# A hybrid decoder step on one core: the order of 32 attention units, small ones first and then large and small in turn

## The chip, the cores and the metric

The kernel runs on one core of a Trainium2 chip. The metric is the device time of one execution in microseconds. The kernel before took 1853.89 us, the median of three runs (1848.98 to 1856.36). The traces come from one profiled execution of it.

## The reference, cut to what matters

One decoder layer is computed for a prompt of 512 rows and for 8 sample sequences of 4 rows, with shared weights: a modulated norm, one wide input projection, three mixers (A, B, C) whose outputs are gated by SiLU paths, an output projection and a gated residual. The change touches only the attention of A and C over the prompt. For the prompt, A is attention of 8 heads (two key heads) in three branches over the keys up to the query: compressed keys, selected blocks and a window. With 512 rows all blocks are selected, so the last two are plain causal attention over two different key sets. C is attention of 4 heads over the keys that an indexer kept (a mask here).

```python
s_c = einsum(q, kc) * scale + bias;  p_c = masked_softmax(s_c);  o_c = p_c @ vc   # compressed, 31 keys
s_s = einsum(q, k_s) * scale + bias; p_s = masked_softmax(s_s);  o_s = p_s @ v_s  # selected blocks
s_w = einsum(q, kw) * scale + bias;  p_w = masked_softmax(s_w);  o_w = p_w @ vw   # window
o = g0 * o_c + g1 * o_s + g2 * o_w           # g: sigmoid gates, one per query row and head
mixed = concat(o_a * silu, o_b * silu, o_c * silu);  y = x + gate * (mixed @ w_out)
```

## The kernel before, in words

The program has five stages, separated by waits of all engines on each other: the sample's compression keys and the modulation, the input projection, the prompt attention, the sample attention, the output projection. The order of the work on each engine is the order in which its instructions are written; there is no planner in this stage. Semaphores tie the engines together.

The prompt attention is a list `units` (L639) of 48 entries: 32 for A (4 query tiles of 128 rows, 8 heads) and then 16 for C (4 query tiles, 4 heads). Query tile i sees i + 1 key tiles of 128, so a unit (A, i, h) has i + 1 key tiles in the two wide branches and 8i + 7 compressed keys. Before, A's units go by query tile: the eight units of tile 0, then tile 1, 2 and 3.

Each engine walks the list as a pipeline, and step n of its loop touches several units:

- TensorE (L1775): `qk(n)`, the scores of the three branches (L1729 compressed, L1730 selected, L1731 window; L1733 for C) into banks 6, 0 and 1; `turn_p(n-2)`, which transposes the probabilities (L1746 window into bank 4, L1747 compressed into bank 5, L1749 selected into bank 3); `pv(n-3)`, the products with the values (L1765 compressed, L1767 window, L1769 selected; L1772 for C).
- VectorE (L2791): `scores(n)`, which adds the bias, takes the maximum and writes the scores to one of three buffers SP (L2359, a helper; L2747 negates the maxima); `norm(n-1)`, which scales the probabilities by the gates over the sums (L2762 to L2768); `take_win(n-2)`, which copies the transposed window part out of banks 5 and 4 (L2779, L2780); `gated(n-3)`, which multiplies the output into the SiLU path in the buffer mix (L2788).
- ScalarE (L2288): `exps(n)`, the three exponentials (L2278); `take_slc(n-2)`, which copies the transposed selected part out of bank 3 (L2286).

The waits that matter: `qk(u)` waits until `scores(u-1)` has read the banks (q_s); `scores(u)` waits for `qk(u)` (q_ps) and, for its buffer, for the transposes of u-3 (q_t); `exps(u)` follows `scores(u)`, and `norm(u)` follows `exps(u)`; `turn_p(u)` waits for `norm(u)` (q_p) and for both copies of u-1 (q_ta of ScalarE, q_td of VectorE), since all units share banks 3, 4 and 5; `pv(u)` waits for the copies of u and for `gated(u-2)`.

The bias of A and C lies in a buffer of 512 columns for each of 12 heads, and comes in four transfers of 128 columns, one for each further key distance, issued in order from SyncE's queue at the stage's start (L1072) together with the SiLU paths (L1074, L1075, L1078). Unit (A, i, 0) waits for the transfer i (L2738, L2739). The SiLU paths of A are waited for at the first `gated` of A, those of C at the first of C. Loads of the next stage are released when all of A's qk, scores and outputs are done (`NUA` = 32 counts, L1102, L1107, L1276).

All the matmuls of this stage are of 32-bit operands and issue as two instructions for a product and one for a transpose.

Of the kernel before, what the change touches and what calls it, by code (L numbers as in the profile page):

```python
# [42 lines left out]
QT = T // P  # L43
# [8 lines left out]
AH, KVH, G = 8, 2, 4  # L52
CH = 4
# [118 lines left out]
class Count:  # L172
# [13 lines left out]
    def link(self, ins):  # L186
        self(ins)
        self.wait()


def build(nc, I, O):
# [3 lines left out]
    with ExitStack() as ctx:  # L195
# [17 lines left out]
        def region(start):  # L213

            pos = [start]

            def place(name, rows, words, dt=F32):
                t = sb(name, rows, words, dt, at=pos[0])
                pos[0] += 4 * (-(-words // 8) * 8)
                assert pos[0] <= 229344, (name, pos[0])  # L220
                return t
            return place, pos
# [94 lines left out]
        pq, _ = region(iq_at)  # L317
# [12 lines left out]
        smp, _ = region(base_free)  # L330
# [9 lines left out]
        keep, _ = region(free_at + 12 * 1024)  # L340
# [34 lines left out]
        second, _ = region(big0 + 4 * KD * TT)  # L375
# [41 lines left out]
        ou, _ = region(base_free)  # L417
# [131 lines left out]
        at_sem, at_need = (at_in, w1q_in[2], w1q_in[3], wa_in[0]), (16, 48, 48, 32 * (3 * D // 512) + 16)  # L549
# [86 lines left out]
        assert max(ix_slot) < J0  # L636
        early_rounds = [j for j in range(J0 + 10, njobs) if j < normT[0] or (j in normT and (j - normT[0]) % 3 != 2)]
        assert len(early_rounds) == EARLY_ROUNDS
        units = [("A", i, h) for i in range(QT) for h in range(AH)] + [("C", i, h) for i in range(QT) for h in range(CH)]  # L639
        NUA = QT * AH  # L640


# [170 lines left out]
        for p in range(3, NPOS):  # L813
            if p in ada_slots:
                n = ada_slots.index(p)
# [1534 lines left out]
        def _(v):  # L2350
# [7 lines left out]
            def ttr(out, a, b, acc):  # L2358
                return V.tensor_tensor_reduce(out=out, in0=a, in1=b, scale=1.0, scalar=FLOOR, op0=ALU.add, op1=ALU.max, accum_out=acc)  # L2359
# [220 lines left out]
            for j, (kind, b, t, c) in enumerate(jobs):  # L2580
# [27 lines left out]
                if j in ix_slot:  # L2608
                    s = ix_slot[j]
                    i = s[1]  # L2610
                    nk = P * (i + 1)
                    if s[0] == "dots":
                        _, i, h, n = s
# [30 lines left out]
                if j in staged_set:  # L2644
                    n = staged.index(j)
                    if n >= 4:
                        v.wait_ge(st_out[n % 4], 16 * (n // 4))
                        i = staged[n - 4]
# [24 lines left out]
                elif kind in ("vslc", "vwin"):  # L2673
                    x = 0 if kind == "vslc" else CW
                    V.tensor_copy(vnat3[:, t, x:x + CW] if t < QT else vN[:, x:x + CW], bk[0:w, 0:CW]).then_inc(m_free, 1)
                else:
# [4 lines left out]
                    elif kind in ("cq", "aq"):  # L2681
                        n = normT.index(j)
# [21 lines left out]
                    else:  # L2704
                        n = silj.index(j)
# [26 lines left out]
            def scores(u):  # L2732
                grp, i, h = units[u]
                nk = P * (i + 1)
                s, a = SP_[u % 3], 16 * (u % 4)
                off = 384 - P * i
                if (grp, h) == ("A", 0):
                    v.wait_ge(at_sem[i], at_need[i])  # L2738
                v.wait_ge(q_ps, u + 1)  # L2739
                if u >= 3:  # L2740
                    v.wait_ge(q_t, u - 2)
                if grp == "A":
                    n = 8 * i + 7
                    ttr(s[:, 1024:1024 + n], bank[6][:, 0:n], b3[:, h, off + 31:off + 31 + 16 * (n - 1) + 1:16], as_[:, a:a + 1])
                    ttr(s[:, 0:nk], bank[0][:, 0:nk], b3[:, h, off:off + nk], as_[:, a + 1:a + 2])
                    link(ttr(s[:, 512:512 + nk], bank[1][:, 0:nk], b3[:, h, off:off + nk], as_[:, a + 2:a + 3]))
                    V.tensor_scalar(as_[:, a + 3:a + 6], as_[:, a:a + 3], -1.0, None, ALU.mult).then_inc(q_s, 1)  # L2747
                else:
                    if i == 0:
                        link(ttr(s[:, 0:nk], bank[0][:, 0:nk], b3[:, 8 + h, off:off + nk], as_[:, a + 1:a + 2]))  # L2750
                    else:
                        link(V.tensor_tensor(s[:, 0:nk], bank[0][:, 0:nk], b3[:, 8 + h, off:off + nk], ALU.add))
                        link(ttr(s[:, 0:nk], s[:, 0:nk], maskC[:, MOFF[i]:MOFF[i] + nk], as_[:, a + 1:a + 2]))
                    V.tensor_scalar(as_[:, a + 4:a + 5], as_[:, a + 1:a + 2], -1.0, None, ALU.mult).then_inc(q_s, 1)
# [27 lines left out]
            def gated(u):  # L2782
                grp, i, h = units[u]
                v.wait_ge(q_o, u + 1)
                if (i, h) == (0, 0):
                    v.wait_ge(mx_in if grp == "A" else mxc_in, 16)
                m = mix3[:, h if grp == "A" else 12 + h, P * i:P * (i + 1)]
                V.tensor_tensor(m, bank[(7, 2)[u % 2]][:, 0:P], m, ALU.mult).then_inc(q_m, 1)  # L2788

            NU = len(units)  # L2790
            for n in range(NU + 3):  # L2791
                if n < NU:
                    scores(n)
                if 0 <= n - 1 < NU:
                    norm(n - 1)
                if 0 <= n - 2 < NU:
                    take_win(n - 2)
                if 0 <= n - 3 < NU:
                    gated(n - 3)
# [140 lines left out]
```

## Time and profile before

| | us |
|---|---|
| median of three runs | 1853.89 |
| the profiled execution, its own time | 1852.89 |
| its span, first to last instruction | 1851.2 |
| prompt attention, A and C, in the span | about 1210 to 1385 |

| engine | busy in the span | busy in 1210 to 1385 (175 us) |
|---|---|---|
| TensorE | 1702.7 us (92%) | 161.06 |
| VectorE | 1078.4 us (58%) | 137.45 |
| ScalarE | 663.8 us (36%) | 74.55 |

Times in the rows below count from the first instruction of the span. A timeline row gives the start, the duration, the engine, the line and the operation, with the tiles that it writes and reads; "x2" at its end means two such instructions merged, and in brackets stands how long the engine sat idle before, and what ended that. Durations of matmuls are modelled and overlap the next one, so differences of start times are used for TensorE. A row of the windows view gives a stretch, its length, the busy time (and count) of TensorE's matmuls, its weight loads, VectorE, ScalarE and GpSimd, then the granted clock of TensorE (1.00 is 2.4 GHz, 0.50 is 1.2 GHz) and the share and rate of the DMA engines.

### The profile page before, as it was taken

To read this page: it belongs to the slowest core of one execution; us is meant where nothing else is said; L and a number is where in the kernel's file an instruction comes from. 1 tells how busy PE (TensorE), PEld (TensorE's weight loads), DVE (VectorE), ACT (ScalarE), POOL (GpSimd) and SP (SyncE) were. 2 spreads that over 40 slices of the span, in tenths; PEclk is the share of its full clock that TensorE was granted. 3 is DMA by queue.
4 is the path that set the end of the run, shared out by engine and by line. 5 is a ranking of instruction groups with operands and counts; after the bars stand their busy time and mean duration, and the time that the engine had idled before them with its cause. 6 is when DMAs were issued, how large, how long until landed. Compare 5 with 4: busy or idle time off the path is not lost.

```text
span 1851.2 us, 35188 instructions
## 1 busy us (share of the span) xinstructions
PE 1702.7 (92%) x13549; PEld 1493.7 (81%) x13549; DVE 1078.4 (58%) x2125; ACT 663.8 (36%) x1349; POOL 222.2 (12%) x412
## 2 busy tenths in 40 slices
PE   5899989999899989999999999989987778689996
PEld 3888878889898878988999999967764444489996
DVE  5666586556443566444567783778779766152331
ACT  4555565555712222233223321135434333240110
POOL 1000000000001001333000000030010254600000
PEclk9999999999899999999999999979999877689998
DMA  9978786996522322467562333290037698734330
GB/s 245 268 218 225 211 217 191 287 268 191 148 74 69 108 62 88 126 187 215 155 195 71 87 105 81 70 302 15 27 113 214 182 308 240 218 116 140 122 112 26
DMA packets 280834, 291.41 MB, mean 157 GB/s; under 512 B 33493, under 2 KB 241862, under 8 KB 278861
## 3 DMA queue, kind: packets, MB, share of 16 engines
q1 hardware_dynamic: 238689, 210.82, 40.2%
q0 software_dynamic: 20000, 62.03, 10.2%
q10 hardware_dynamic: 21978, 16.30, 3.2%
q8 instruction: 108, 1.77, 0.4%
q14 instruction: 59, 0.48, 0.1%
HBM read 272.74 MB, written 29.14 MB: 163 GB/s over the span
## 4 chain that ended last, share of the span: by engine, by line
PE 76%; DVE 6%; issue 5%; DMA 5%; SPq 4%; ACT 2%; ACTq 1%; POOL 1%; POOLq 0%; DVEq 0%
PE bank L1652 6%; PE bank L1654 6%; PE bank L1653 6%; PE bank L1404 4%; PE bank L1405 4%; PE bank L1406 4%; PE bank L1952 4%; PE bank L1954 4%; PE bank L1953 3%; PE bank L1696 3%; PE bank L1382 3%; PE bank L1697 3%; PE bank L1698 3%; PE bank L1355 2%; DMA hw_raw<-in_w_in_dram 2%
## 5 line engine op out<-in xcount | busy, mean ns | idle before, releaser
L1652 PE MATMUL bank<-h_lo,hw_hi 128*128 128x272 f32 x1024 | 306.6, 299 | 0.9 <-DVE hw_lo L2578 0.9
L1654 PE MATMUL bank<-h_hi,hw_hi 128*128 128x272 f32 x1024 | 296.8, 290 | 0.0
L1653 PE MATMUL bank<-h_hi,hw_lo 128*128 128x272 f32 x1024 | 295.4, 289 | 0.0
L1404 PE MATMUL bank<-w1hi,xl 128*128 128x256 f32 x768 | 226.3, 295 | 6.3 <-DVE hraw L2456 3.9
L1405 PE MATMUL bank<-w1lo,xh 128*128 128x256 f32 x768 | 218.3, 284 | 0.0
L1406 PE MATMUL bank<-w1hi,xh 128*128 128x256 f32 x768 | 218.0, 284 | 0.0
L1652 PEld LDWEIGHTS bank<-h_lo,hw_hi 128*128 128x128 f32 x1024 | 193.5, 189 | 13.0 <-issue 12.2
L1653 PEld LDWEIGHTS bank<-h_hi,hw_lo 128*128 128x128 f32 x1024 | 193.9, 189 | 1.5 <-issue 1.0
L1654 PEld LDWEIGHTS bank<-h_hi,hw_hi 128*128 128x128 f32 x1024 | 193.3, 189 | 0.0
L2408 DVE TENSOR_TENSOR xd<-bank,xd 128x256 f32<-128x256 f32 (+1 forms) x256 | 90.3, 413 | 139.9 <-ACT xd L2026 139.4
L2578 DVE TENSOR_TENSOR hw_lo<-hw_raw,hw_hi 128x1024 fp32r<-128x1024 f32 x64 | 78.2, 1221 | 144.2 <-ACT hw_hi L2165 121.6
L1952 PE MATMUL bank<-mix_lo,wo_hi 128*128 128x272 f32 x512 | 150.4, 294 | 5.8 <-DVE mix_lo L2879 5.8
L1404 PEld LDWEIGHTS bank<-w1hi,xl 128*128 128x128 f32 x768 | 148.0, 193 | 8.5 <-issue 6.9
L1954 PE MATMUL bank<-mix_hi,wo_hi 128*128 128x272 f32 x512 | 148.9, 291 | 0.0
L1405 PEld LDWEIGHTS bank<-w1lo,xh 128*128 128x128 f32 x768 | 148.2, 193 | 0.4
L1953 PE MATMUL bank<-mix_hi,wo_lo 128*128 128x272 f32 x512 | 148.0, 289 | 0.0
L1406 PEld LDWEIGHTS bank<-w1hi,xh 128*128 128x128 f32 x768 | 148.0, 193 | 0.0
L1696 PE MATMUL bank<-pw_hi,h_lo 128*128 128x256 f32 x448 | 130.2, 291 | 0.0
L1697 PE MATMUL bank<-pw_lo,h_hi 128*128 128x256 f32 x448 | 127.5, 285 | 0.0
L1698 PE MATMUL bank<-pw_hi,h_hi 128*128 128x256 f32 x448 | 126.7, 283 | 0.0
L2413 DVE TENSOR_TENSOR xl<-xd,xh 128x512 fp32r<-128x512 f32 (+1 forms) x192 | 120.8, 684 | 2.2
L2031 ACT CAST xh<-xd 128x512 fp32r<-128x512 f32 (+1 forms) x192 | 113.3, 618 | 17.3 <-DVE xd L2408 14.7
(425 smaller groups left out, 3499.9 us busy)
## 6 DMA issues: line engine op xcount, KB each, us to landing
wa<-in_w_ada_dram SPq DMA_DIRECT2D x48, 1024.0 KB, 7.8
hw_raw<-in_w_in_dram SPq DMA_DIRECT2D x64, 512.0 KB, 4.0
xnat<-in_cache_a_kv_dram SPq DMA_DIRECT2D x248, 128.0 KB, 6.9
pw_raw<-in_w_in_dram SPq DMA_DIRECT2D x16, 1024.0 KB, 7.6
vr<-in_cache_a_kv_dram POOLq DMA_DIRECT2D x128, 128.0 KB, 5.8
wo<-in_w_out_dram SPq DMA_DIRECT2D x8, 2048.0 KB, 11.8
w1c<-in_a_cmp_w_dram SPq DMA_DIRECT2D x16, 512.0 KB, 6.7
kn<-in_cache_a_kv_dram SPq DMA_DIRECT2D x64, 128.0 KB, 3.0
```

The lines of the kernel that those rows point to most:

```text
L1404: mm(o, lo, wh, start=at, stop=False, skip_group_check=True)
L1405: mm(o, hi, wl, start=False, stop=False, skip_group_check=True)
L1406: last = mm(o, hi, wh, start=False, stop=end, skip_group_check=True)
L1652: mm(o, wh, hl[:, k, tc], start=(k == 0), stop=False)
L1653: mm(o, wl, hh[:, k, tc], start=False, stop=False)
L1654: last = mm(o, wh, hh[:, k, tc], start=False, stop=(k == KD - 1))
L1696: mm(o, hl[:, k, tc], wh, start=(k == 0), stop=False)
L1697: mm(o, hh[:, k, tc], wl, start=False, stop=False)
L1698: last = mm(o, hh[:, k, tc], wh, start=False, stop=(k == KD - 1))
L1952: mm(o, wh[:, k, :], ml[:, k, cols], start=(k == 0), stop=False)
L1953: mm(o, wl[:, k, :], mh[:, k, cols], start=False, stop=False)
L1954: last = mm(o, wh[:, k, :], mh[:, k, cols], start=False, stop=(k == KD - 1))
```

## The change

The units of A get another order. First come six small units (query tiles 0 and 1): two of tile 0, one of tile 1, two of tile 0, one of tile 1. Then the large units, the eight of tile 3 and then the eight of tile 2, alternate with the ten small ones that are left (four of tile 0, six of tile 1); the last six large ones of tile 2 stand alone. C's units follow as before. With numbers from 0: units 0, 1, 3, 4, 7, 9, 11, 13 are of tile 0; 2, 5, 15, 17, 19, 21, 23, 25 of tile 1; 6, 8, ..., 20 of tile 3; 22, 24 and 26 to 31 of tile 2. VectorE waits for the bias transfers up to the largest tile seen so far: unit 0 for the first, unit 2 for the second, unit 6 for the third and fourth. The first `gated` of A and of C is found by the unit's number.

```diff
-        units = [("A", i, h) for i in range(QT) for h in range(AH)] + [("C", i, h) for i in range(QT) for h in range(CH)]
+        small = [("A", i, h) for i in (0, 1) for h in range(AH)]
+        large = [("A", i, h) for i in (3, 2) for h in range(AH)]
+        units = small[0:2] + [("A", 1, 0)] + small[2:4] + [("A", 1, 1)]
+        small = [u for u in small if u not in units]
+        while large:
+            units += large[0:1] + small[0:1]
+            large, small = large[1:], small[1:]
+        units += [("C", i, h) for i in range(QT) for h in range(CH)]
+        tiles_ready = [max(i for _, i, _ in units[0:n + 1]) + 1 for n in range(len(units))]
...
-                if (grp, h) == ("A", 0):
-                    v.wait_ge(at_sem[i], at_need[i])
+                for x in range(tiles_ready[u - 1] if u else 0, tiles_ready[u]):
+                    v.wait_ge(at_sem[x], at_need[x])
...
-                if (i, h) == (0, 0):
+                if u == 0 or u == NUA:
                     v.wait_ge(mx_in if grp == "A" else mxc_in, 16)
```

## Rows read from the trace of the kernel before

**Rows 1.** Windows view of A's stretch, three parts.
```profile
1225.49:1240.66 15.17, 15.17 (x61) 12.64 (x61) 9.81 (x64) 5.24 (x28) 3.79 (x7) 0.50 1.05 393
1240.66:1243.20 2.54, 2.54 (x10) 2.00 (x9) 0.40 (x3) 0.00 (x0) 2.22 (x6) 0.51 1.01 197
1243.20:1340.00 96.80, 96.16 (x596) 73.55 (x594) 81.30 (x383) 46.27 (x168) 2.95 (x6) 1.00 0.11 31
```
**Rows 2.** Timeline of TensorE, one step among four-tile units at full clock.
```profile
1323.51 0.30 PE L1729 MATMUL bank<-kcP,aqT 128*128 128x31 f32 x2
...
1325.45 0.60 PE L1746 MATMUL bank<-con,SP 128*128 128x128 f32 x4
...
1326.52 0.48 PE L1765 MATMUL bank<-PTP,vcP 31*128 31x128 f32 x2
...
1328.83 0.30 PE L1729 MATMUL bank<-kcP,aqT 128*128 128x31 f32 x2
```

**Rows 3.** Timeline of TensorE, one step among two-tile units at full clock.
```profile
1260.14 0.29 PE L1729 MATMUL bank<-kcP,aqT 128*128 128x15 f32 x2
...
1261.23 0.38 PE L1746 MATMUL bank<-con,SP 128*128 128x128 f32 x2
...
1261.87 0.48 PE L1765 MATMUL bank<-PTP,vcP 15*128 15x128 f32 x2
...
1263.28 0.29 PE L1729 MATMUL bank<-kcP,aqT 128*128 128x15 f32 x2
```

**Rows 4.** Timeline of TensorE, one step among one-tile units at half clock.
```profile
1229.28 0.43 PE L1729 MATMUL bank<-kcP,aqT 128*128 128x7 f32 x2
...
1230.56 0.42 PE L1746 MATMUL bank<-con,SP 128*128 128x128 f32 x1
...
1231.34 0.79 PE L1765 MATMUL bank<-PTP,vcP 7*128 7x128 f32 x2
...
1233.08 0.43 PE L1729 MATMUL bank<-kcP,aqT 128*128 128x7 f32 x2
```

**Rows 5.** Timeline of TensorE, pv of a one-tile unit at full clock.
```profile
1246.36 0.48 PE L1765 MATMUL bank<-PTP,vcP 7*128 7x128 f32 x2
...
1247.32 0.29 PE L1729 MATMUL bank<-kcP,aqT 128*128 128x15 f32 x2
```

**Rows 6.** Timeline of TensorE and ScalarE where C's first unit follows A's last.
```profile
1336.09 0.60 PE L1746 MATMUL bank<-con,SP 128*128 128x128 f32 x4
...
1339.47 0.39 PE L1733 MATMUL bank<-ckT,cqT 128*128 128x128 f32 x2
1340.40 0.63 PE L1746 MATMUL bank<-con,SP 128*128 128x128 f32 x4 [0.55 <-DVE PTP L2780]
...
1339.69 0.56 ACT L2286 COPY PTP<-bank 128x512 f32<-128x512 f32 x1
```

**Rows 7.** Bias transfers (L1072): the second alone, all four; VectorE's third scores.
```profile
L1072 SPq DMA_DIRECT2D bias<-bias_repeated x1: 434/434/434, 1209.6 to 1209.6; - x1
DMA to landing us min/median/max: 13.2/13.2/13.2
...
L1072 SPq DMA_DIRECT2D bias<-bias_repeated x4: 367/3082/5840, 1208.3 to 1215.8; - x4
DMA to landing us min/median/max: 4.8/12.8/15.4
...
1220.50 0.17 DVE L2359 CUSTOM_DVE_ANT_0 SP<-bank,bias 128x7 f32<-128x7 f32 x1 [0.66 <-PE bank L1731]
```

**Rows 8.** Timeline of TensorE, the first two-tile qk and what follows it.
```profile
1240.66 0.45 PE L1729 MATMUL bank<-kcP,aqT 128*128 128x15 f32 x2
...
1242.80 0.42 PE L1746 MATMUL bank<-con,SP 128*128 128x128 f32 x1
```

**Rows 9.** Windows view of a stretch of C's units, columns as in rows 1.
```profile
1352.40:1355.80 3.40, 2.12 (x9) 1.18 (x9) 3.14 (x16) 1.50 (x6) 0.00 (x0) 1.00 1.06 339
1355.80:1359.20 3.40, 3.37 (x13) 2.48 (x12) 2.69 (x14) 0.97 (x4) 0.00 (x0) 0.50 0.41 129
```

## The prediction

> **What bounds the kernel now.** I read the windows view first, for the stretch that the diff touches, then the timeline engine by engine. One unit is one query tile of 128 rows for one head; I call it one-tile to four-tile by the key tiles that it sees (i + 1). Three things are to be seen. TensorE has no slack there: it is busy 96.16 of the 96.80 us after the clock came up, while VectorE is busy 81.30 and ScalarE 46.27 [rows 1]. Before that the stage ran at half clock (0.50, 1.2 GHz) up to 1243.2, and TensorE was busy all of that too [rows 1]. And inside a unit TensorE's three pieces (scores qk, transposes, value products pv) follow each other without a gap [rows 2, 3]. So reordering can't take work off the engine that bounds the stage; the new order can only move the clock's rise and open or close waits of TensorE.
>
> TensorE's pieces, as differences of start times. Four-tile: transposes 1326.52 - 1325.45 = 1.07 us, pv 1328.83 - 1326.52 = 2.31 [rows 2]. Two-tile: qk 1261.23 - 1260.14 = 1.09, pv 1263.28 - 1261.87 = 1.41 [rows 3]. One-tile at half clock: qk 1.28, transposes 0.78, pv 1.74, together 3.80 [rows 4]; at full clock its pv took 1247.32 - 1246.36 = 0.96 [rows 5], a ratio of 0.55, which gives qk 0.71 and transposes 0.43.
>
> **What one step waits for.** TensorE's step n issues qk(n), transposes(n-2), pv(n-3). Transposes(n-2) write the banks that the copies of unit n-3 read, so they wait for both copies: VectorE's of the window part, which stands behind scores(n-1) and norm(n-2), and ScalarE's of the selected part, which stands behind the three exponentials of unit n-1. With all neighbours of one size this is hidden: between the end of qk(n-1) and transposes(n-2) TensorE has transposes(n-3), pv(n-4) and qk(n) to do, and a larger unit n-1 comes with larger work. It is not hidden where a small qk follows a large unit. The trace has that once, where the first C unit follows the last four-tile ones [rows 6]: qk of the last A unit ended at 1336.09, TensorE had done the rest and begun C's short qk at 1339.47, then sat idle for 0.55 us by the profile, and the transposes started at 1340.40, just after ScalarE's copy (1339.69 + 0.56 = 1340.25). So they can't start earlier than 1340.40 - 1336.09 = 4.31 us after the end of a four-tile qk, when a four-tile unit's copies precede. The new order puts a small unit behind nearly every large one, so this single stall becomes the pattern.
>
> **The change part by part.** The counts of every instruction, DMA and wait stay; only places move.
>
> (a) The third unit is now two-tile and its scores wait for the second bias tile: issued at 1209.6, landed 13.2 us later, 1222.8 [rows 7]. The third unit's scores ran at 1220.50 [rows 7]; with a two-tile qk at half clock (1242.80 - 1240.66 = 2.14, against 1.28 [rows 4, 8]) they would be due at 1220.50 + 0.86 = 1221.36. VectorE waits 1.4, with release 1.5 us; behind it in VectorE's queue stand norm(1) and the window copy of unit 0, for which TensorE's transposes(1) wait, and qk(3) waits for the scores themselves, so nothing covers it. Bounds: 0 (a wait gains nothing), and 3.7 if this transfer took the 15.4 of the slowest of the four [rows 7]. The seventh unit needs the last two tiles; the last was issued at 1215.8 and even 15.4 us make that 1231.2 [rows 7], while its qk starts about 1237.6 (next step). That wait costs nothing.
>
> (b) The clock. In rows it stayed at 0.50 through fifteen microseconds of gapless one-tile units, and came up at 1243.2, 2.5 us after the first gapless two-tile qk began at 1240.66 [rows 1, 8]. In the new order, at half clock, from the end of the first pv (1225.5, the start of the gapless stretch [rows 1]) later by 0.86 + 1.5: 1227.9; the step of unit 4 takes 1.28 + two-tile transposes of 0.64 / 0.55 = 1.2 [rows 3] + 1.74, to 1232.1; that of unit 5 takes 2.14 + 0.78 + 2.6 (1.41 / 0.55), to 1237.6, where the first four-tile qk starts. A rise 2.5 us after either two-tile unit 5's start or that is 1234.6 or 1240.1; I take the middle, 1237.4, 5.8 us sooner. A microsecond at half clock does 0.55 of the work, so this gives 5.8 x 0.45 = -2.6 us. Bounds: 0, since nothing in the denser large units would hold it down past 1243.2, and, if the clock rose as early as the gapless stretch begins (1225.5), 17.7 x 0.45 = -8.0.
>
> (c) The waits behind large units, at full clock: 4.31 less TensorE's own work in between. Units 7, 9, 11, 13 are one-tile behind a four-tile. For 11 and 13: 1.07 + 0.96 + 0.71 = 2.74, a wait of 1.57 each. For 9 the pv in between is that of two-tile unit 5: 3.19, a wait of 1.12. For 7 both pieces are one-tile, 0.43 + 0.96 + 0.71 = 2.10, and the copy waited for is a one-tile one; I take 0.3 off the 4.31 for that (at most the 0.56 of the copy could go) and get 1.9. Units 15 to 21 are two-tile behind four-tile: two with 1.07 + 0.96 + 1.09 = 3.12, waits of 1.19, two with a pv of 1.41, 3.57, waits of 0.74. Units 23 and 25 follow three-tile units, between 0 and 0.74; I take 0.3 each. Sum 1.9 + 1.12 + 2 x 1.57 + 2 x 1.19 + 2 x 0.74 + 0.6 = 10.6 us. Nothing gives it back: the next step, transposes of the small unit and pv and qk of large ones, has 0.43 + 2.31 + 1.94 us of TensorE work (the last from 1325.45 - 1323.51 [rows 2]) with its inputs ready, so it runs at TensorE's pace. Bounds: -0.6 if the queues overlap more than I read and even the idle that the stage has now goes [rows 1], and 10 x 1.9 = 19 if each small unit waited as unit 7.
>
> (d) The clock under these waits. In the C units it fell to 0.50 at 1355.8, for 3.4 us, after a stretch in which TensorE was busy 2.12 of 3.40 [rows 9]. In a four-tile and one-tile pair the still time is 1.6 beside 2.7 of work, as thin in places. I take one such fall, 3.4 x 0.45 = 1.5 us; bounds 0, and one in each of the eight four-tile pairs, 12.
>
> The C units, the loads of the next stage (released by the last A unit's qk, scores and pv, as before) and the tail order of A into C keep their places relative to A's end, so the shift goes through to the end. Sum: 1.5 - 2.6 + 10.6 + 1.5 = +11.0. The profiled execution took 1852.89 us (span 1851.2 and 1.7 around it), 1.0 below the median of the three runs: 1852.89 + 11.0 = 1863.9, said as 1864.
>
> **The rivals.** *The clock comes up early.* Once TensorE is gapless at 1225.5 the clock would rise at once: -8.0 instead of -2.6, 1858.5, and with the waits shortened to the four one-tile ones (6.2) 1854.1: not slower. It decides if the granted clock is 1.00 by about 1228. For it: two-tile units now stand third and sixth. Against it: gapless one-tile units did not raise it before [rows 1]. The Trainium skill, TensorE: Matmul & The Clock Gate, section "What's actually happening", has the default state throttled and activity releasing it; by that rule alone this rival would be likely. The trace shows fifteen microseconds of back-to-back rows without a release, so the measurement decides.
>
> *The copies are not in the way.* If ScalarE's and VectorE's slack (46 and 81 of 97 us busy [rows 1]) lets them serve TensorE in time, only (a) and (b) are left: 1852.89 - 1.1 = 1851.8, no change. Against it: queue order, not load, makes the wait in rows 6.
>
> *The clock falls again and again.* With a fall in each of the eight pairs (d) becomes 12: 1874. For it: rows 9. Against it: a fall slows TensorE and so hides the next wait, and the pv and qk of large units that follow are dense.
>
> **How the numbers follow.** My forecast has 0.62, falls again and again 0.15, copies not in the way 0.13, clock early 0.10. The forecast's own range is 1858 to 1870; with the rivals 8 in 10 lie between 1852 and 1874. The measurement tells about 0.5% from no change, 9.3 us, so slower begins at 1863.2 against the median of 1853.89. Slower: a little over half of the forecast's 0.62 and all of the 0.15, 0.50. Faster than 1844.6 needs an early clock and no waits: 0.04. The rest, 0.46, is the same.
>
> **What would show it.** In the changed trace: VectorE's third scores wait for a DMA to about 1222.8; the clock is 1.00 from 1234 to 1240; TensorE has gaps of 1.1 to 1.9 us before the transposes (L1746) behind each four-tile unit, released by ScalarE's or VectorE's copy, some 10 us in all, none before; the first C unit's qk, at 1339.47 now [rows 6], starts about 11 us later. I am wrong if TensorE's busy time stays gapless through the mixed units, or if the clock is low for much of them.

## The result and the profile after

The changed kernel took 1868.18 us, the median of 11 runs, and the kernel before 1856.65 in the same session: a ratio of 1.0069 (95% interval 1.0041 to 1.0096). One of the 11 runs, at 2134.2 us and a granted clock of 0.736, is a slow one and is left out of the ratio. In a later session, the run `e8_change_again` below, the ratio was 1.0046 (1.0028 to 1.0065). So the change is slower by about half a per cent: both intervals lie above 1, and the two ratios lie on either side of the 0.5% that the prediction took as the bound of slower. The 1868.18 lies within the forecast's range of 1858 to 1870, 4.2 above its 1864.

The profiled execution took 1868.18 us, with a span of 1866.5, 15.3 longer than before. Lines of the changed kernel have numbers higher by 8 from the stage on (transposes L1754, ScalarE's copy L2294, VectorE's copy L2788), those of the experiments by 2 to 8. I measure the stage from the second unit's qk, whose work starts the pipeline, to the first C unit's qk: 1339.47 - 1216.20 = 123.27 us before, 1355.95 - 1218.82 = 137.13 after, 13.86 more. Here are TensorE's second qk, C's first qk and C's last products, first before, then after (the end of the stage before, 1339.47, is in [rows 6]):

```profile
1216.20 0.60 PE L1729 MATMUL bank<-kcP,aqT 128*128 128x7 f32 x2 [4.45 <-DVE as__150 L2747]
...
1383.04 2.00 PE L1772 MATMUL bank<-PTP,cvnat 128*128 128x128 f32 x16
```

```profile
1218.82 0.60 PE L1737 MATMUL bank<-kcP,aqT 128*128 128x7 f32 x2 [4.45 <-DVE as__150 L2755]
...
1355.95 0.39 PE L1741 MATMUL bank<-ckT,cqT 128*128 128x128 f32 x2
...
1397.31 2.00 PE L1780 MATMUL bank<-PTP,cvnat 128*128 128x128 f32 x16
```

Of the span's 15.3 us, 2.6 lie ahead of the second qk, with the same instructions, 11.65 between it and the start of C's last products (166.84 before, 178.49 after), and 1.0 behind them (468.2 and 469.2 us to the end). So most of what moved is in the stage. Next the windows view, with the columns of [rows 1]:

```profile
1228.19:1240.45 12.26, 12.26 (x46) 9.91 (x46) 7.64 (x47) 4.26 (x21) 1.12 (x2) 0.50 1.04 410
1240.45:1243.44 2.99, 2.99 (x8) 1.44 (x8) 0.29 (x1) 0.00 (x0) 2.68 (x5) 0.65 1.12 310
1243.44:1355.95 112.51, 103.94 (x636) 80.41 (x634) 85.24 (x413) 47.96 (x180) 4.83 (x9) 0.97 0.11 30
```

Against [rows 1], where TensorE was idle 0.64 of 96.80 us, it is idle 8.57 of 112.51. The clock came up while the first four-tile qk ran, and its mean of 0.97 over the third stretch says that it was at half for some 7 us again. The timeline of TensorE names where it sat idle; these are all the transposes (L1754) with a wait in that stretch:

```profile
1247.59 0.41 PE L1754 MATMUL bank<-con,SP 128*128 128x128 f32 x2 [1.11 <-ACT PTP L2294]
...
1255.42 0.30 PE L1754 MATMUL bank<-con,SP 128*128 128x128 f32 x1 [0.95 <-ACT PTP L2294]
...
1264.38 0.30 PE L1754 MATMUL bank<-con,SP 128*128 128x128 f32 x1 [1.39 <-ACT PTP L2294]
...
1273.33 0.45 PE L1754 MATMUL bank<-con,SP 128*128 128x128 f32 x1 [1.39 <-ACT PTP L2294]
...
1285.46 0.30 PE L1754 MATMUL bank<-con,SP 128*128 128x128 f32 x1 [0.98 <-ACT PTP L2294]
...
1294.42 0.41 PE L1754 MATMUL bank<-con,SP 128*128 128x128 f32 x2 [0.97 <-ACT PTP L2294]
...
1303.60 0.41 PE L1754 MATMUL bank<-con,SP 128*128 128x128 f32 x2 [0.53 <-ACT PTP L2294]
...
1312.77 0.41 PE L1754 MATMUL bank<-con,SP 128*128 128x128 f32 x2 [0.53 <-ACT PTP L2294]
```

There are eight, 7.85 us in sum, one for each small unit behind a four-tile one, and all end with ScalarE's copy. The kernel before had two short waits of this kind behind the clock's rise. Its view of waits shows them; the columns are who waited, for whom, the sum, how often, and the longest:

```profile
PE bank L1746 <- ACT PTP L2286: 0.3, 1, 0.3
PE bank L1746 <- DVE PTP L2780: 0.2, 1, 0.2
```

The third of the eight shows the mechanism best. Here are the transposes that follow the four-tile qk before it (their start, 1260.11, is taken as the end of that qk), what ScalarE and VectorE did, and the same point one pair later:

```profile
1260.11 0.60 PE L1754 MATMUL bank<-con,SP 128*128 128x128 f32 x4
...
1261.98 0.32 ACT L2286 ACTIVATE SP<-SP,as__150 128x31 f32<-128x31 f32 x1 [4.83 <-DVE as__150 L2755]
...
1263.19 0.67 DVE L2788 COPY PTP<-bank 128x512 f32<-128x512 f32 x1
...
1263.71 0.56 ACT L2294 COPY PTP<-bank 128x512 f32<-128x512 f32 x1
...
1269.07 0.60 PE L1754 MATMUL bank<-con,SP 128*128 128x128 f32 x4
```

The exponentials of the large unit hold ScalarE until 1263.71, its copy ends at 1264.27, VectorE's at 1263.86, and TensorE starts at 1264.38: 4.27 us after the qk, where [rows 6] had 4.31. The pair takes 1269.07 - 1260.11 = 8.96 us; its pieces and the wait by the prediction are 1.07 + 0.96 + 0.71 + 1.57 + 0.43 + 2.31 + 1.94 = 8.99. (The profile counts a wait from the modelled end of the last matmul, so 1.39 there is 1.57 by start times.)

The third unit's scores, in the timeline of TensorE (its transposes behind the third qk) and VectorE, and the fall of the clock, in the windows view:

```profile
1223.72 0.42 PE L1754 MATMUL bank<-con,SP 128*128 128x128 f32 x1
...
1225.45 0.17 DVE L2367 CUSTOM_DVE_ANT_0 SP<-bank,bias 128x15 f32<-128x15 f32 x1 [3.00 <-DMA bias<-bias_repeated]
```

```profile
1271.00:1273.30 2.30, 0.94 (x9) 0.75 (x7) 2.22 (x13) 2.23 (x7) 0.00 (x0) 0.99 0.00 0
1274.13:1280.00 5.87, 5.87 (x23) 5.13 (x23) 1.77 (x7) 0.94 (x6) 0.00 (x0) 0.50 0.00 0
```

The wait for the second bias tile is there: the third qk was over by 1223.72, the scores began at 1225.45. The clock is at half right behind the fourth wait, and the whole large piece that follows, 5.87 us without a gap, runs at 1.2 GHz.

### The profile page after: what moved, and what is told of

Its sections match the earlier page's. It is cut to its first block, busy times and chain, and to the rows that moved or that the text cites. A ratio compares the mean times of both kernels' runs of the same rounds, so it can differ in the third digit from the quotient of the medians.

```text
span 1866.5 us, 35190 instructions
## 1 busy us (share of the span) xinstructions
PE 1701.9 (91%) x13549; PEld 1492.2 (80%) x13549; DVE 1078.8 (58%) x2125; ACT 663.0 (36%) x1349; POOL 222.6 (12%) x412
## 4 chain that ended last, share of the span: by engine, by line
PE 73%; DVE 6%; DMA 6%; issue 5%; SPq 4%; ACT 3%; ACTq 1%; POOL 0%; POOLq 0%; DVEq 0%
PE bank L1660 6%; PE bank L1662 6%; PE bank L1661 6%; PE bank L1412 4%; PE bank L1413 4%; PE bank L1414 4%; PE bank L1960 4%; PE bank L1962 4%; PE bank L1961 3%; PE bank L1704 3%; PE bank L1705 3%; PE bank L1706 3%; PE bank L1390 3%; PE bank L1363 2%; DMA hw_raw<-in_w_in_dram 2%
## 5 line engine op out<-in xcount | busy, mean ns | idle before, releaser
L2039 ACT CAST xh<-xd 128x512 fp32r<-128x512 f32 (+1 forms) x192 | 113.4, 618 | 16.6 <-DVE xd L2416 13.9
```

## The experiments

The theory: the turn of large and small costs TensorE's waits for the copies, in the order in which the engines were told to work; the clock and the bias add to it. The rivals: the new start is the harm; the waits are VectorE's; they come with any mixing.

In the table the stage is measured as above. "Idle" is TensorE's whole idle time in it behind the second qk. "Low" is the time at half clock, twice the missing share of the granted clock over stretches of 5 us in the windows view: up to the clock's rise, and later in the stage. "Rest" is stage - idle - 0.45 x low, with the prediction's 0.45. Ratios are against the kernel before in the same session, with 95% intervals.

| kernel | stage, us | idle | low to the rise + later | rest | ratio (interval) |
|---|---|---|---|---|---|
| before | 123.27 | 1.62 | 26.9 + 0 | 109.5 | 1 |
| after | 137.13 | 11.38 | 23.7 + 6.8 | 112.0 | 1.0069 (1.0041 to 1.0096) |
| e1_start_only | 119.61 | 3.66 | 14.3 + 0 | 109.5 | 0.9973 (0.9953 to 0.9992) |
| e2_large_in_a_row | 123.22 | 3.65 | 13.9 + 0 | 113.3 | 0.9979 (0.9959 to 0.9998) |
| e3_copy_first | 130.85 | 8.45 | 23.0 + 0 | 112.0 | 1.0016 (0.9997 to 1.0034) |
| e4_bias_first | 138.26 | 10.02 | 17.9 + 17.0 | 112.5 | 1.0034 (1.0017 to 1.0051) |
| e5_both_copies_first | 130.93 | 8.23 | 23.9 + 0 | 111.9 | 1.0034 (1.0012 to 1.0057) |
| e6_two_tile_early | 119.58 | 2.67 | 14.8 + 0 | 110.3 | 0.9983 (0.9962 to 1.0005) |
| e7_two_and_two | 131.60 | 8.42 | 23.9 + 0 | 112.4 | 1.0040 (1.0021 to 1.0059) |
| e8_change_again | 140.15 | 11.40 | 23.0 + 13.6 | 112.3 | 1.0046 (1.0028 to 1.0065) |
| e9_start_again | 121.69 | 3.64 | 19.3 + 0 | 109.4 | 0.9986 (0.9965 to 1.0007) |
| e10_start_bias_first | 118.34 | 2.40 | 13.1 + 0 | 110.0 | 0.9990 (0.9971 to 1.0010) |

The rest is the same within 0.9 us for each kind of end: 109.4 to 110.3 where four-tile units come last, 111.9 to 112.5 where three-tile units do, 113.3 where two-tile ones do. Part of these steps is the measure: at the first C qk the last units still have two transposes and three pv to go, 2 x 1.07 + 3 x 2.31 = 9.1 us with four-tile units and 1.8 less with three-tile ones (0.86 and 1.86 a piece), 3.6 less with two-tile ones. With that taken off, the rest lies between 109.4 and 110.7 in all twelve rows, so idle time and low clock account for the stage to within 1.3 us.

**The start alone, and large units in a row.** One edit each, in place of the loop that makes large and small alternate:

```diff
-        while large:
-            units += large[0:1] + small[0:1]
-            large, small = large[1:], small[1:]
+        units += small + [("A", i, h) for i in (2, 3) for h in range(AH)]    # e1
+        units += large + small                                               # e2
```

> The six small units first as in the change, then the other small ones in a row, then the third and the fourth query tile, nothing in turn. Measured from the second unit's qk to the first C unit's qk, the stage took 123.3 us before and 137.1 after. Theory (the turn of large and small costs TensorE's waits, the start costs the bias wait): no wait of TensorE for a copy among A's units, the 3.0 us wait for the second bias tile stays, the clock comes up somewhat later than after the change since one-tile units follow the six; stage 124 to 128 us, about 10 us less than after, time within 0.3% of before. Rival 1 (the start does the harm, by the bias wait and the clock): stage 132 us or more. Rival 2 (the time is lost outside the stage): stage 137.

> The six small units first, then the sixteen large ones in a row, then the ten small ones that are left, then C. Same start and same clock rise as after the change, only the turn of large and small is gone. Theory: of the eight waits of TensorE for ScalarE's copy (8 us in sum) one or two are left, where small ones first follow a large one; the fall of the clock inside the stage goes too; the one-tile units near the end run at VectorE's pace, some 1.5 us more; stage 126 to 130 us against 137.1 after. Rival 1 (large units early are the harm, by their bias or the clock, not the turn): stage 134 us or more.

Both were below what any theory said: the same six units first, and the stage shorter than before. TensorE's waits behind the rise, from the view of waits, of `e1` and of `e2`:

```profile
PE bank L1752 <- DVE PTP L2786: 0.8, 3, 0.4
PE bank L1752 <- ACT PTP L2292: 0.3, 1, 0.3
```

```profile
PE bank L1735 <- DVE as__150 L2753: 0.5, 1, 0.5
PE bank L1752 <- DVE PTP L2786: 0.4, 2, 0.2
```

The columns are those of the view of waits above. The turn was the cause of the waits, and the rival of the harmful start falls. What the theory had missed is the clock, which rose at 14 us here and at 24 after the change.

**The copies first.** In `e3` ScalarE's loop makes `take_slc(n - 2)` before `exps(n)`, and in `e5` VectorE's loop also makes `take_win(n - 2)` before `norm(n - 1)`:

```diff
-                if n < len(units):
-                    exps(n)
                 if 0 <= n - 2 < len(units):
                     take_slc(n - 2)
+                if n < len(units):
+                    exps(n)
```

> The changed kernel, but ScalarE makes the copy of unit n-2 before the exponentials of unit n instead of after. Theory (the copy is late because it stands behind the exponentials of a large unit): TensorE's waits for ScalarE's copy go, and what is late next is VectorE's copy, which ends some 0.4 us earlier than ScalarE's did; so each of the eight waits shrinks by about 0.4 us and is released by VectorE; with the fall of the clock gone or not, stage 131 to 135 us. Rival 1 (the waits come from VectorE anyway and ScalarE is only named): stage 137, waits as before. Rival 2 (ScalarE's copy was all): waits gone, stage 127 to 129.

> As the kernel with ScalarE's copy first (stage 130.9 us, seven of eight waits shorter, in sum 5.4 us, released by VectorE's copy), and VectorE now makes its copy of unit n-2 before it scales the probabilities of unit n-1. Theory (the work of VectorE between two large scores is the limit, whichever piece comes last): the scaling of the small unit takes the copy's place as what is late, since scores, copy and scaling end at the same time in either order; waits in sum 5 to 6 us, released by the scaling instead of the copy, stage 129 to 133 us without a fall of the clock. Rival (the copy's place is the cause, as it was on ScalarE): waits under 2 us, stage 126 to 128.

TensorE's waits behind the rise, of the changed kernel, of `e3` and of `e5`:

```profile
PE bank L1754 <- ACT PTP L2294: 7.9, 8, 1.4
...
```

```profile
PE bank L1754 <- DVE PTP L2788: 5.4, 8, 1.0
...
```

```profile
PE bank L1754 <- DVE SP L2776: 4.7, 8, 0.9
...
```

The eight waits stay and change hands: ScalarE's copy, then VectorE's copy, then VectorE's scaling of the small unit. The first move takes 2.5 us off the sum, the second 0.7. So ScalarE's order was the last link, as said, and behind it stands VectorE's whole work between two scores, which the one other order of its pieces that was tried hardly shortens. `e3` expected waits to shrink by 0.4 us each; they did by 0.3. Neither stage had a fall of the clock, and so both lie near 131. `e5`'s waits, 4.7, were a little under its 5 to 6.

**Two and two.** The slices `0:1` and `1:` of the loop become `0:2` and `2:`.

> The changed kernel, but after the six small units two large and two small ones take turns instead of one and one. Theory (a wait comes wherever a small unit's qk directly follows a large unit, and its size is 4.31 us, less 0.3 where the copy is a small unit's, less TensorE's work in between): only every second small unit follows a large one; for the two one-tile ones 4.0 - 2.1 = 1.9 us, for the three two-tile ones 4.0 - (0.64 + 1.41 + 1.09) = 0.9 us, five waits and some 6 us in sum instead of eight with 7.85; stage 2 us shorter than the changed kernel with as many falls of the clock. Rival (any mixing of sizes costs the same per small unit): ten waits, 8 us or more.

```profile
PE bank L1754 <- ACT PTP L2294: 3.8, 4, 1.2
PE bank L1737 <- DVE as__150 L2755: 1.2, 3, 0.6
PE bank L1754 <- DVE PTP L2788: 0.8, 3, 0.3
```

Four waits for ScalarE's copy instead of eight, 3.8 us, the two largest (1.22 and 1.11) at the one-tile units. Three waits of 0.35 to 0.55 are of another kind: qk itself waits for the large unit's scores, which the sum had left out. All together the view has 5.8 us, where the changed kernel has 8.4 (7.85 and 0.55). That is near the 6 that were said only with these three; the waits for the copies alone make 4.6. The rival was right in the count, ten, but not in the size, 8 or more. The four large waits (0.70 to 1.22) stand where a small unit comes directly behind four-tile ones, and the other waits for a copy are at most 0.33; so the place of the small unit, more than the mixing, makes the wait. The stage is 5.5 us shorter, where 2 were said: 3.0 are idle time, and 3.0 are the clock, which did not fall in this profile (the rest went 0.4 the other way).

**The change again, and the bias first.** `e8` is the changed kernel unaltered; `e4` issues the four bias transfers ahead of A's SiLU paths.

```diff
-                if i == 0:
-                    sp.dma_start(mix3[:, 0:8, :], dm[:, 0:8, :]).then_inc(mx_in, 16)
+            sp.dma_start(mix3[:, 0:8, :], dm[:, 0:8, :]).then_inc(mx_in, 16)     # behind the loop over i
```

> The changed kernel once more, on the same chip as the others. Theory: the eight waits and their sum (7.85 us) are fixed by the order and repeat within 0.2 us; the clock's rise and its falls are not, so the stage lies between 131 (early rise, no fall) and 140 us; time 0.3 to 0.9% over before. Rival (the waits vary as much as the clock): a sum of waits off by over 1 us.

> The changed kernel, but the four bias transfers are issued ahead of A's SiLU paths. Theory (the third unit waits for the second bias tile because 2176 KB of SiLU paths are ahead of it in the queue): the 3.0 us wait shrinks under 0.5 us, the first gated output does not wait long for the SiLU paths, stage 133 to 135 us, time 0.1 to 0.2% under after, more than a time can tell but for the trace to show. Rival (the transfer is slow by its 512-byte pieces, not by its place): the wait stays at 2 us or more.

The sum of the eight waits came out as 7.87 in `e8` (7.85 in the first profile), as the theory had it. The clock did not repeat; the windows view from the rise to C, of `e8` and of `e4`:

```profile
1246.00:1361.82 115.82, 107.15 (x635) 82.67 (x633) 85.20 (x413) 47.95 (x180) 5.29 (x10) 0.94 0.11 29
```

```profile
1245.00:1364.25 119.25, 110.70 (x644) 84.58 (x644) 86.17 (x418) 48.78 (x185) 8.78 (x16) 0.93 0.15 45
```

Each had three falls, of 3.4 and 6.8 us, 13.6 and 17.0 in sum, always in the stretch of four-tile and one-tile pairs; the changed kernel's first profile had one of 6.8, `e3`, `e5` and `e7` none. `e8` and the first profile of the change have the same instructions and the same waits, 6.1 us of low time between them and 3.02 in the stage: 0.5 per us. In `e4` the wait for the bias went, as expected, and VectorE waited 1.7 us for the SiLU paths instead; TensorE's gap shrank from 2.02 to 0.67 us. The stage of 133 to 135 us did not come: at 0.45 the falls cost 7.7 us here, against 3.1 in the changed kernel's first profile.

**The start again, and with the bias first.** `e9` is `e1` unaltered, `e10` has the edits of `e1` and `e4`.

> The kernel with the six small units first and all others in rows, once more. It asks whether the clock's early rise (14.3 us after the second unit's qk, against 23 to 24 in five of the six kernels that have the same six units and then take turns) belongs to this order or to chance. Theory (chance: up to there the work is the same): rise anywhere from 14 to 27 us, stage 119.6 + 0.45 us for each us that it comes later. Rival (it belongs to the order): rise at 14 to 15, stage 119.5 to 120.5. Time 0.1 to 0.4% under before by either, since times hold many executions.

> The same order with the bias transfers ahead of the SiLU paths, the two changes that helped put together. Theory: TensorE's early gap shrinks from 1.67 to 0.67 us as it did in the other kernel with this edit, a wait of 1 to 2 us for the SiLU paths comes up on VectorE beside TensorE's work; stage 1 us shorter at the same rise; the time not to be told from the kernel without it. Rival: the wait for the SiLU paths holds TensorE too, stage as long or longer.

The clock is seen in the windows view of the first 30 us behind the second qk, of `e1` and of `e9`:

```profile
1216.95:1246.95 30.00, 26.44 (x141) 21.16 (x141) 21.98 (x143) 13.46 (x68) 12.69 (x25) 0.76 1.06 337
```

```profile
1218.39:1248.39 30.00, 26.43 (x129) 21.17 (x129) 20.06 (x132) 12.16 (x61) 12.72 (x25) 0.68 1.06 335
```

The same kernel had its clock up at 14.3 us in one execution and at 19.3 in the other, and a stage 2.08 longer, 0.42 per us. So the rise varies from one execution to the next. Before the change, with eight one-tile units first, its one profile has 26.9, and the eleven other rows of the table, all with a two-tile unit in the third place, have 13.1 to 23.9. With one profile of before, and a spread of 5 us within one kernel, it is not shown that the two-tile unit is the reason. `e10` had the gap of 0.67 us and the wait of 1.6 us for the SiLU paths that were said, and the shortest stage.

**A last order,** two one-tile units, the eight two-tile ones, the other one-tile ones, then tiles 2 and 3 in rows, with the bias first:

```diff
+        units = [("A", 0, h) for h in (0, 1)] + [("A", 1, h) for h in range(AH)] + [("A", 0, h) for h in range(2, AH)]
+        units += [("A", i, h) for i in (2, 3) for h in range(AH)]
```

> Another order: two one-tile units, the eight two-tile ones, the six other one-tile ones, then three-tile and four-tile units in rows; bias transfers ahead of the SiLU paths. Theory: gapless two-tile units from the third on bring the clock up 14 to 18 us after the second unit's qk instead of 27, so the one-tile units run at full clock; no turn of large and small; stage 117 to 120 us against 123.3 before, time 0.2 to 0.4% under before. Rival (the clock's rise is by chance, as the same six units had it at 14, 18 and 24 us): a rise anywhere up to 25 us, stage 119 to 124, time as before.

A rise at 14.8 us and a stage of 119.58, as the theory had it. Its ratio includes 1, as do those of `e9` and `e10`. Of the versions that keep the sizes in rows, `e1` (0.9973) and `e2` (0.9979) were below the kernel before in their session, with intervals just under 1, and when `e1` was run again its interval reached 1.0007. All of them are faster than the changed kernel; that one of them is faster than the kernel before is likely, by 0.1 to 0.3%, and not settled.

## Why the prediction was right, step by step

**What bounds the stage.** Right: TensorE had no slack, and the new order gave it waits. Of the 13.86 us at C's first qk, 11.65 were left at C's last products. In between, the kernel before had 1.8 us more of A's work to do (see the rest, above) and 3.4 us at half clock in C's units ([rows 9], some 1.5 us), and C after the change some 1.1 us of other time. None of the eleven other profiles has a fall in C, so those 1.5 us belong to one execution. The stages behind took the shift.

**(a) The bias.** Forecast 1.5 us. The scores began 1225.45 - 1223.72 = 1.7 us after the qk was over, and TensorE's gap grew from 0.25 before to 2.02, 1.8 us. The transfer took the 13.2 us of before. (The 3.00 beside the row count VectorE's idle time, that for the qk too.)

**(b) The clock's rise.** Forecast 5.8 us sooner, -2.6. It came 3.2 us sooner in the profile, -1.4, and other executions of the same six units show 13.9 to 23.9 instead of 26.9. The range that I gave it, up to -8.0, holds them. By the rule of the Trainium skill that was named with the early rival (TensorE: Matmul & The Clock Gate, "What's actually happening"), activity releases the clock. The clock did rise, but not at once: 12.26 us of gapless units ran at 0.50 before it.

**(c) The waits.** Forecast 10.6 us. By the profile 7.85, and by start times about 0.17 more for each, 9.2. Place, number and releaser were right for the eight four-tile pairs; unit 7 split into 0.55 ahead of its qk and 1.11 behind, and the two three-tile pairs, put at 0.6, had none. The price from [rows 6] was put down to ScalarE's copy; VectorE's ended beside it there, at 1340.26 against 1340.25, and `e3` shows that it is the next to be late:

```profile
1339.59 0.67 DVE L2780 COPY PTP<-bank 128x512 f32<-128x512 f32 x1
```

**(d) The falls.** Forecast one fall, 1.5 us. This profile had one of 6.8 us, about 3.1 at 0.45; over six executions with large and small in turn it was 0 to 17.0 us of low time. A size, not a mechanism, was off, and it is the term that differs most between executions.

**The sum.** Forecast +11.0. The stage shows 13.86, of which 9.76 are idle, 0.45 x 3.6 = 1.6 low clock, and 2.5 the change in the rest, most of it the measure's own 1.8. The medians show 11.5 us in the first session and 7.4 in the second. That the sum came out so near is luck in part. Waits and bias were put at 12.1 us, and idle time rose by 9.76; the clock was put at a gain of 1.1, and cost 1.6. These two misses, 2.3 too much and 2.7 too little, cancel. The place, the number and the releaser of the waits are no luck. Of the 4.3 us by which 1868.18 lies over 1863.9, 3.8 are the base: the sum started from 1852.89, and the kernel before had a median of 1856.65 beside it. That the copies are not in the way is refuted by the eight waits; that the clock falls again and again is what `e4` and `e8` saw in part, at three falls instead of eight.

## What to carry to other kernels

In a software pipeline written out over several engines, a step of one size waits for steps of the sizes around it, so before mixing sizes, write down for each wait which neighbours' work stands ahead of it on the releasing engine and which stands ahead of the waiter; small work behind a large step does not hide the wait that large work hid. If a stage's bound engine has no idle time, another order can only add some, unless it changes the clock. A single stall at a transition in the trace is a measured price for a pattern that one means to repeat.

## What the runs showed that was not expected

The moment of the clock's rise is worth nearly as much as the waits: with two two-tile units among the first six, and sizes in rows after them, the clock came up 7.6 to 13.8 us sooner than in the profile of the kernel before (19.3 to 13.1 against 26.9), at 0.42 to 0.5 us of stage per us. Whether the order of the first units brings that, and what fixes the moment within 13 to 24 us for the same instructions, stays open.

The clock fell in the mixed stretch though TensorE was never idle for more than 1.4 us at a time by the profile. The Trainium skill, TensorE: Matmul & The Clock Gate, "Why this matters for your kernels", ties such falls to long idle gaps between bursts. These rows show falls without a long gap, among the pairs of four-tile and one-tile units, and in some executions only.
